# Order of the last loads and of the one-hot matrices at the end of the expert loops

### What does this kernel compute?

```python
def hierarchical_moe(h, w_group, b_group, w_expert, b_expert, w_gate, w_up, w_down):
    """Top-1 group, then top-2 experts inside the group; gate = p_group * p_expert."""
    ...
    weights = (g_w * e_w).reshape(-1)
    expert_ids = (g_idx[:, None] * EXPERTS_PER_GROUP + top_i.astype(jnp.int32)).reshape(-1)
    y = expert_dispatch(xf, expert_ids, weights, w_gate, w_up, w_down)
    return y.reshape(B, S, D)

def expert_dispatch(xf, expert_ids, weights, w_gate, w_up, w_down):
    ...
    def run_block(args):
        xb, e = args
        hid = jax.nn.silu(xb @ w_gate[e]) * (xb @ w_up[e])
        return hid @ w_down[e]

    ys = lax.map(run_block, (xs, block_expert)).reshape(n_slots, D)
    ys = ys * slot_w[:, None].astype(ys.dtype)
    out = jnp.zeros((N + 1, D), ys.dtype).at[slot_tok].add(ys)
    return out[:N]

def second_block(...):
    for i in range(DEPTH_2):
        ...
        y = hierarchical_moe(h, ...)
        x = x + g2 * y
    return rms_norm(x, final_norm_g)
```

### What was edited?

In the second layer, the right column halves of the last pair's down weights are issued right behind the left ones, and the sync engine then waits for the last scatter and issues the result loads. On VectorE the function `hidden` is split in two, `turned` and `hidden`, whose order in the loop is as before; for the last pair the one-hot matrices are built between them, in a place of the arena that the pair's other data doesn't use, and without a wait for its hidden rows. In the final sequence the scaling of the right half of the last rows stands ahead of the last tile's combine.

```diff
@@ moe_sync
     sp.wait_ge(m.downed, last + 1)
     down_part(slice(0, KH), slice(0, 512), t.down_landed)
+    down_part(slice(0, KH // 2), slice(512, D), t.right_landed[0])
+    down_part(slice(KH // 2, KH), slice(512, D), t.right_landed[1])
     sp.wait_ge(t.y_stored, last * 16 + 16)
     load_results(sp, k, t)
-    down_part(slice(0, KH // 2), slice(512, D), t.right_landed[0])
-    down_part(slice(KH // 2, KH), slice(512, D), t.right_landed[1])
@@ moe_vector
-    def hidden(i):
+    def turned(i):
         dve.wait_ge(m.x_turned, i + 2)
         dve.wait_ge(m.upped, i + 1)
...
         ins.then_inc(m.xT_dve, 1)
+
+    def hidden(i):
         dve.wait_ge(m.upped, i + 2)
...
     for i in range(2):
+        turned(i)
         hidden(i)
...
     with dve.Fori(0, last - 2) as i:
+        turned(i + 2)
         hidden(i + 2)
         results(i + 2)
+    turned(last)
+    last_slots_vector(dve, k, m, ch, last, t.whole)
     hidden(last)
-    last_slots_vector(dve, k, m, ch, last, t.whole)
@@ last_slots_vector
-    dve.wait_ge(m.hidden, last + 2)
     ch.after(done)
@@ final_vector
     final_half_vector(dve, k, cb, 1, 0)
     final_half_vector(dve, k, cb, 2, 0)
+    final_ys_vector(dve, k, cb, 1)
     combine_vector(dve, k, t, cb, 3)
     final_half_vector(dve, k, cb, 3, 0)
-    final_ys_vector(dve, k, cb, 1)
@@ place
-    k.last_hot, k.last_diag = at(10240, TT, P), at(9216, 4, P)
+    k.last_hot, k.last_diag = at(12800, TT, P), at(9216, 4, P)
```

### What did one profiled run look like?

How to read it: one execution, slowest core, us unless ns; L and a number is a source line. 1 busy time by engine, 2 the same in 40 slices (tenths; PEclk the granted TensorE clock), 3 DMA queues, 4 the chain that set the end, 5 groups by cost and what they waited for, 6 DMA issues and landing times. The chain is left out here.

```text
span 2342.0 us, 25349 instructions
## 1 busy us (share of the span) xinstructions
PE 2102.9 (90%) x9926; PEld 1228.7 (52%) x9926; DVE 854.9 (37%) x1622; ACT 399.9 (17%) x875; POOL 239.5 (10%) x465
## 2 busy tenths in 40 slices
PE   8999999999999998998877877789999988777776
PEld 4454448888886885573322222268764633222222
DVE  2355626666535539451111110165572411110114
ACT  2222411000003007321000000120061110000001
POOL 3121102000000001211111101000000111100110
PEclk9999999999999999999999899999999999999999
DMA  8568826322122205059999999943213899999997
GB/s 279 189 213 286 292 87 233 108 72 102 65 65 105 72 1 216 28 228 387 402 427 428 426 427 414 406 152 108 74 56 135 332 423 413 428 428 427 426 422 281
DMA packets 130741, 589.10 MB, mean 252 GB/s; under 512 B 18105, under 2 KB 29825, under 8 KB 105693
## 3 DMA queue, kind: packets, MB, share of 16 engines
q1 hardware_dynamic: 115008, 548.74, 58.8%
q0 software_dynamic: 15040, 38.85, 4.6%
q10 hardware_dynamic: 604, 0.27, 0.1%
HBM read 571.34 MB, written 30.65 MB: 257 GB/s over the span
## 5 line engine op out<-in xcount | busy, mean ns | idle before, releaser
L2525 PE MATMUL ps<-ring,arena 128*64 128x512 f32 x1920 | 439.2, 597 | 92.9 <-ACT arena L2574 51.9
L2525 PEld LDWEIGHTS ps<-ring,arena 128*64 128x64 f32 x1920 | 139.8, 137 | 361.8 <-issue 275.0
L2563 PE MATMUL ps<-ring,arena 128*64 128x512 f32 x928 | 235.5, 666 | 56.7 <-DMA ring<-in_expert_w_down 48.3
L2603 DVE TENSOR_TENSOR arena<-ps,arena 128x512 f32<-128x512 f32 x32 | 22.1, 691 | 501.3 <-PE ps L2525 501.3
L2563 PEld LDWEIGHTS ps<-ring,arena 128*64 128x64 f32 x928 | 80.1, 152 | 192.1 <-issue 185.2
L2608 DVE TENSOR_TENSOR arena<-ps,arena 128x1024 f32<-128x1024 f32 x30 | 36.7, 1225 | 324.7 <-PE ps L2563 324.7
L1187 PE MATMUL ps<-hT,ring 128*128 128x256 f32 x640 | 141.6, 379 | 0.0
L1187 PEld LDWEIGHTS ps<-hT,ring 128*128 128x128 f32 x640 | 121.7, 190 | 16.3
L2574 ACT ACTIVATE arena<-ps,mod 128x128 f32<-128x128 f32 x128 | 48.1, 456 | 347.6 <-PE ps L2515 347.6
L1187 PE MATMUL ps<-ring 128*128 128x256 f32 x480 | 106.9, 379 | 0.0
L1573 PE MATMUL ps<-ring 128*128 128x256 f32 x480 | 106.1, 379 | 0.0
(11 more groups left out here) (446 smaller groups left out, 2890.5 us busy)
## 6 DMA issues: line engine op xcount, KB each, us to landing
ring<-in_expert_w_gate SPq DMA_DIRECT2D x60, 2048.0 KB, 17.3
ring<-in_expert_w_up SPq DMA_DIRECT2D x58, 2048.0 KB, 18.1
ring<-in_expert_w_down SPq DMA_DIRECT2D x56, 2048.0 KB, 18.4
ring<-in_ada_w SPq DMA_DIRECT2D x24, 2048.0 KB, 11.0
ring<-in_diff_w_in SPq DMA_DIRECT2D x6, 2048.0 KB, 8.3
ring<-in_sb_w_in SPq DMA_DIRECT2D x6, 2048.0 KB, 19.1
ring<-in_ffn_w_gate SPq DMA_DIRECT2D x5, 2048.0 KB, 13.1
ring<-in_ffn_w_val SPq DMA_DIRECT2D x5, 2048.0 KB, 8.2
```

Of the source, the lines that this page charges most:

```text
L2525: mm = pe.matmul(k.ps[slots, 2 + kind, :], k.xT[:, c, slots], w[:, c, :], start=(c == 0), stop=(c == KD - 1))
L2563: mm = pe.matmul(k.ps[slots, 5 + half, :], k.hTt[:, c, slots], w[:, c, half * 512:(half + 1) * 512], start=(c == 0), stop=(c == KH - 1))
L2603: dve.tensor_tensor(k.hid[:, :], k.ps[:, 3, :], k.sg[:, :], ALU.mult).then_inc(m.hidden, 1)
```

### How fast was the old version?

| | |
|---|---|
| time, median of 3 runs | 2344.9 us (2343.55 to 2349.17) |
| the profiled execution | 2343.82 us, span 2342.0 us |
| granted TensorE clock, mean | 0.978 of full speed |
| busy: PE, DVE, ACT, POOL | 2102.9 (90%), 854.9 (37%), 399.9 (17%), 239.5 us (10%) |
| DMA over the span | 589.10 MB, mean 252 GB/s |
| first layer's last pair to its first combine | 1500.66 to 1521.59 us of the span |
| second layer's last pair to the end | 2294.95 to 2342.0 us of the span |

### Did it help?

The edit hardly moved the run time (+0.30%).

The changed kernel is slower: 2352.34 us as the median of 12 runs (2348.57 to 2354.72), against 2345.7 us of the kernel before in the same comparison (12 runs, 2341.97 to 2351.19). The ratio is 1.0030, with a 95% interval from 1.0022 to 1.0038, so about 5 to 9 us. The profiled execution took 2349.91 us with a span of 2348.2 us, 6.2 us more than the span before; the mean granted clock is the same (0.980 and 0.978). So the two traces can show nearly all of the loss.

A forecast was written before the change was run, and what follows sets the result against it. VectorE was taken to bound the second layer's tail. First combine 3.0 us later, sequence about 0.1 shorter, first layer 0 to 0.1: about 2.5 to 3 us more, likeliest 2347 us, range 2342.5 to 2350.5.

The forecast's parts named there:

- the first part: Second layer's tail, bound by VectorE: 2 MB of weights ahead of the results make the first combine 3.0 us later.
- the recovered bandwidth: Second layer's DMA queue: right weights fill a stretch running at 243 GB/s; some allowed for in 2.5 to 3 us more.
- a filled hole in the queue: Second layer's DMA queue: if filled in full, first results land as early as now and time stays near 2345 us.
- That term: Second layer's first combine: about 2316.2 instead of 2313.22, 3.0 us later, using the first layer's 12.38 us.
- the right product is ready early: Second layer's final sequence: early right product removes VectorE's 0.93 us wait for placing.
- counter-item: Second layer's final sequence: last left square, 0.63 us on ScalarE, follows the later last combine, taking back nearly all 0.93 us.
- The strongest counter-case: Second layer: stored rows' DMA held behind longer queue, result loads some 5 us later, end near 2352; clearly slower: chance 0.05.
- The sum: Whole kernel: later first combine, slightly shorter sequence and first layer together make about 2.5 to 3 us more.

### Why was the prediction wrong?

The main cause of the measured loss is that the stored results stand behind 2 MB of right-half weights in the sync engine's queue. VectorE adds each tile's stored result rows to it, which is called its combine here. VectorE, on which the end of the kernel hangs without slack, starts its first combine 13.40 us after the last up product begins and not 9.39, 4.0 us later. With that reordering of the loads alone in the old kernel, the time rose from 2344.75 to 2348.94 us. The second cause is the scaling of the right half, moved ahead of the last combine: it waits 2.32 us for the right product (the last pair's down product for the right half of the columns), which TensorE does too late. With the two causes the stretch from the start of the last up product to the end, the tail, grew by 6.94 us. Putting the scaling back cut it by 2.26 us; doing the right product earlier on TensorE cut it by 3.26.

- **Direction and mechanism of the first part: right.** The prediction said that VectorE binds the tail and that the results would come later by their place in the queue. It allowed for a little of the recovered bandwidth, and held it possible that a filled hole in the queue would bring the first results as early as before. The hole was filled (378 GB/s instead of 243 between 2304 and 2308 us), and the results still came later. It took the delay from the first layer, where whole weights already stood ahead of the results: 12.38 us, so 3.0 us later than before. Measured were 13.40 and 4.01.
- **That term was sized about 1 us too small, in part for a reason that stays open.** The result loads were issued 1.17 us behind the start of the last up product, where before it was 0.45 us. The last scatter, for which they wait, landed 9.5 us after its issue at 2293.97, so near 2303.5; but the sync engine was still issuing weights until 2304.12. Its six issues began at 2291.40, and the fourth took 8.17 us. In the chain of waits of the changed kernel (start us, us, what; L2486 issues the down weights, L2498 waits for the scatter):

```profile
2293.53 8.17 SPq L2486
...
2303.03 1.09 SPq L2486
...
2304.17 0.04 SPq L2498
...
2304.26 12.20 DMA arena<-output_rows
```

  In the four kernels that had the right weights ahead of the results, the loads were issued 0.77, 0.79, 1.17 and 1.33 us behind the start of the last up product, and the first combine came at 13.14, 13.17, 13.40 and 13.54, each 12.2 to 12.4 us after the issue. So the later issue goes with a later combine there. It is not all of the missing 1 us: in the first layer before the change the loads were issued 1.81 us behind the last up product's start and the first combine still came at 12.38. The windows view of two stretches, the first layer's before the change and the second layer's after it, from the start of the last up product to the first combine, shows another difference (busy us of PE, PEld, DVE, ACT and POOL, then granted clock, DMA share, GB/s):

```profile
1509.21:1521.59 12.38, 8.62 (x38) 3.09 (x40) 2.11 (x10) 1.41 (x2) 0.00 (x0) 0.94 0.91 351
2303.09:2316.49 13.40, 11.49 (x52) 3.82 (x52) 0.70 (x2) 1.87 (x2) 0.00 (x0) 1.00 1.02 391
```

  At 351 GB/s over 12.38 us the first layer moved 4.35 MB in that time, and at 391 GB/s over 13.40 us the second moved 5.24 MB. So the transfers were not slower; more data moved before the first combine could start. Why more was left to move is not shown. What is clear is the stretch from issue to use: 12.23 us here, of which 12.20 are the transfer, and 7.55 us with the loads' order put back (2307.84 to 2315.39). The kernel before could not use all of that, as its first combine also stood behind the one-hot work. The Trainium skill, page "DMA: Bandwidth & Descriptors", section "Queues, rings and completion order", says that each DMA engine takes the descriptors of one ring in their order; the two durations agree with it.
- **The step that failed: "the right product is ready early".** The prediction concluded that the wait for placing (bringing the last pair's rows to their tokens on TensorE) goes, and that VectorE's sequence from its first combine to the right halves keeps its length. It looked at when the weights arrive and left out TensorE's own order. There the left placing stands ahead of the right product, and the left placing waits for VectorE. A late first combine therefore makes the right product late too: it ran from 2326.51 to 2330.16, and VectorE wanted it about 2.3 us before its end. In the old order the last combine and the left half of the last tile, 3.3 us of work, lay in just that gap. The forecast was a sequence 0.1 us shorter; it became 2.94 longer, 18.53 us and not 15.59. With the right product moved ahead on TensorE, the sequence was 15.17 us against 15.59 before, 0.42 us shorter, so the sequence does not grow once the product comes in time. The prediction's counter-item was seen: with the last combine later in the order, VectorE waits for ScalarE's sum of squares of the last left half, 0.79 us and not 0.19.
- **The clock was left out.** Scaling the left half stands behind VectorE's late first combines, which kept TensorE idle for 5.09 us, and the next eight matmuls, the left placing, took 5.39 us and not 3.70 at a granted clock of 0.50 (1.2 GHz) in their first stretch. The 1.69 us more are contained in VectorE's two waits for TensorE, so they are part of the 2.94 and not beside it. By these rows, had the placing taken 3.70 us, the right product and the wait for it would have ended 1.69 us earlier; that is an estimate, since no run changed the clock alone.
- **The strongest counter-case gave about the right time, by the wrong way.** It had the scatter of the last stored rows held behind the longer queue, so that the result loads are issued some 5 us later and the kernel ends near 2352 us. The scatter landed 9.5 us after its issue in both kernels, and the result loads were issued at 2304.26 as against 2304.28, 0.72 us later if counted from the last up product. That the time came out near 2352 is chance.
- **The one-hot matrices were judged rightly.** The prediction gave building them earlier almost nothing in the first layer. VectorE waits there for the results in any case, so building the matrices earlier only lengthened that wait, from 3.03 to 4.47 us, and the first combine stayed at 12.36 us against 12.38. In the second layer the wait with the right weights ahead was 5.51 us, and the same holds. With the results ahead of the right weights again, and the rest as changed, the first combine came 1.16 us earlier than in the kernel before, and the earlier scaling, which waited 3.53 us there, took it back.

The sum was 2.5 to 3 us by the prediction, whose likeliest time of 2347 us lies even a little under that (2.1 over 2344.9). It is 6.6 us by the medians; in the traces it is 6.9, of which 4.0 are the late results and 2.9 nearly all the waits for TensorE.

### What carries over to other kernels?

Filling a hole in a DMA queue helps only if what the engine at the end needs first doesn't move back in the queue; ask which tile the binding engine consumes next, and load that one first, even when the total then ends later. Before an operation is moved ahead in one engine's order, follow its producer through the producer's own order too: data that are there early don't make a product that is queued behind something late.

### What did the runs show that was not expected?

The sync engine's issue itself can become a wait: the fourth of six weight loads of 0.5 to 1 MB, issued while the last up weights were still on their way, held the engine for 8.17 us, and the result loads behind it came out in 4.76 us instead of 2.14. The three other kernels with this order show it too, with 7.42 to 9.64 us for that issue. The profile names no releaser for it, and no run here isolated the cause.

The first stretch of the placing after 5.09 us without TensorE work ran at 1.2 GHz (granted 0.50), while after 1.80 us, with the right product done ahead of it, the same work took its usual 3.70 us. In the run with the right product moved, the second placing began after 2.71 us without work and took 5.40 us, at a mean granted clock of 0.66 in its first 3.3 us; VectorE did not wait for it there, so it cost nothing. The length of the pause alone does not decide it: with the scaling put back, the last up product began after 3.72 us without TensorE work and took its usual 7.09 us at a granted clock of 1.00, while with only the loads' order changed it began after 3.75 us and took 8.78 us, at 0.65 in its first 3.84 us.
